# Hybrid SSD and attention encoder layer on 8 cores: one late weight split and four loads in other places

## The chip, the cores and the metric

One Trainium2 chip, eight cores, the same program on each. The metric is the device time in microseconds of the slowest core. Every core computes 128 of the 1,024 tokens of the output, and reads all weights and all of x for itself; no data pass between the cores.

## The reference, cut to what matters

```python
h = rmsnorm(x, pre_mix_norm)
z, xBC, dtf, dtb, q, k, v, gate_a, gate_b = split(h @ w_in)        # 1024 -> 8768 columns
xs, B, C = split(silu(depthwise_conv(xBC, 5 taps)))
y = rmsnorm((bidirectional_ssd(xs, ...) + D * xs) * silu(z), ssd_norm)
y_ssd = y @ w_ssd_proj                                              # 2048 x 1024
y_attn = windowed_gqa(q, k, v, sink) @ w_attn_proj                  # 1024 x 1024
mix = (sigmoid(gate_a) * y_ssd + sigmoid(gate_b) * y_attn) @ w_out  # 1024 x 1024
x1 = x + rmsnorm(mix, post_mix_norm)
h2 = rmsnorm(x1, pre_ffn_norm)
g, u = split(h2 @ w_ffn_in)                                         # 1024 x 5632
out = x1 + rmsnorm((silu(g) * u) @ w_ffn_out, post_ffn_norm)        # 2816 x 1024
```

All in float32.

## The kernel before

Each matrix product is made of three products of rounded parts: every operand is split into a high half (a cast to fp32r) and a low half (value minus high half), and TensorE adds high x high, high x low and low x high. ScalarE makes the high half of a weight piece, VectorE the low half, in place of the raw piece. The engines run programs written out by hand, each in strict order, and meet at semaphores. The SyncE queue (SP) issues all weight transfers in the order of the pieces.

**Stage 1** has 76 weight pieces of 128 x 1024 (512 KB): `PIECES`, with the place of each in `PIECE`. They are k and v; the 20 convolution tiles (`("tile", i)`, i from 0 to 19), one for each step, with q, C, z and gate pieces (`"zg"`) between them, four behind each tile from tile 13 on; and the eight pieces of the attention projection, `("attn", 0)` to `("attn", 7)`, last. Raw pieces land in a ring of `RAW1` = 7 slots (`wraw`), so SP may issue piece n once piece n - 7 is done (`piece_done`). The very last, attn 7, has a place of its own, `last_raw`, in 4 KB of region r1. SP issues it ahead of tile 16, once the four pv products of the attention (`pv_done`, which stand on TensorE ahead of step 13) are made. `conv_done` counts finished convolutions, each four taps on VectorE at L926, over `praw`, two buffers at r3.

**Stage 2** has 45 late pieces of 128 x 2048 (1 MB): `LATE`, numbered by `LPIECE`: ssd 0 to 7 are 0 to 7, out 0 to 3 are 8 to 11, the six ffn blocks are 12 to 33 (four each, the last two), ffn_out 34 to 44. Here a ring has `RAW2` = 9 raw slots: SP may issue piece m once `late_done` has reached m - 8. ScalarE's `late_hi(m)` waits for the landing and for piece m - 5 to be done, and runs `LEAD2` = 4 pieces ahead of TensorE; VectorE's `late_lo(m)` follows it. A piece is 12 matmuls of 512 columns on TensorE.

The order around the change is this. Behind its four stage 2 `out` pieces TensorE runs `keep_warm` matmuls on ones (L1439), then eight transposes of x1 (L1826), more `keep_warm`, then ffn block 0. On ScalarE there follow each other: `late_hi` of pieces 12 to 15 (for out 0 to 3, plus the lead), then `norm_root` of mix, which squares the two PSUM banks of mix into sums (L771 and L773), the scaled copies `h2_hi`, the square of x1, its root, a table load for Silu, and `late_hi(16)`. On VectorE: `late_lo` up to piece 14, waits for `post` and `x_res`, `normed` (which scales mix by the row `post[0]` and adds `x_res`, giving x1, L1327), `h2_lo`, the reciprocal, and `late_lo(15)`.

On SP `x_res` (x of the core's own tokens) and both rows of `post` (the norm weights, each spread over 128 partitions) are issued behind late piece 14, the rows once `late_done` is 8. Both rows share one semaphore, and both are awaited ahead of the norm of mix. `square_y` (L626) makes the sum of squares of y; its scrap output `junk_y` shares its place with `last_raw` and `x_res`. `state_move` copies the last SSD state from PSUM (L531); the state matmuls are at L1516.

Of the kernel before, what the change touches and what calls it, by code (L numbers as in the profile page):

```python
# [17 lines left out]
ALU = mybir.AluOpType  # L18
ACT = mybir.ActivationFunctionType
# [5 lines left out]
P = 128  # L25
# [120 lines left out]
def build_program():  # L146
# [89 lines left out]
    wlo = [at(f"wlo{j}", [P, 1024], ring + j * 4 * K, F32R) for j in range(RAW1)]  # L236
    last_raw = at("last_raw", [P, 1024], r1 + 16 * K)
    last_lo = at("last_lo", [P, 1024], r1 + 16 * K, F32R)

# [18 lines left out]
    y_hi = at("y_hi", [P, XT, CHUNK], r3, F32R)  # L258
    y_lo = at("y_lo", [P, XT, CHUNK], r3c, F32R)
    y_attn = at("y_attn", [P, D], r2 + 8 * K)  # L260
    merged = at("merged", [P, D], r2 + 12 * K)
# [5 lines left out]
    x_res = at("x_res", [P, D], r1 + 16 * K)  # L267
    junk_y = at("junk_y", [P, D], r1 + 16 * K)
    h2_hi = at("h2_hi", [P, KT, CHUNK], r3, F32R)
# [73 lines left out]
    with block:  # L343
# [3 lines left out]
        def _(sp):  # L347
# [23 lines left out]
            for n in range(5, NP1 - 1):  # L371
                if n == PIECE["tile", 16]:
                    sp.wait_ge(S("pv_done"), KV)
                    sp.dma_start(last_raw[:], wp1_d[NP1 - 1]).then_inc(S("last_landed"), 16)
                piece(n)


            sp.wait_ge(S("piece_done"), PIECE["zg", 3, KT - 1] + 1)

            def late(m):  # L380
# [5 lines left out]
            for m in range(NP2):  # L386
                late(m)
                if m == LPIECE["ffn", 0, 2]:
                    sp.wait_ge(S("y_squared"), 3)
                    sp.dma_start(x_res[:], xres_d).then_inc(S("x_res_landed"), 16)  # L390
                    sp.wait_ge(S("late_done"), LPIECE["out", 0])
                    for j in range(2):
                        sp.dma_start(post[j][:], post_d[j:j + 1, :].to_broadcast((P, D))).then_inc(S("post_landed"), 16)
            for j in range(2):
# [60 lines left out]
        def _(act):  # L455
# [303 lines left out]
            def y_high(t):  # L759
                act.wait_ge(S("y_turned"), t // 4 + 1)  # L760
                sc.activation(y_hi[:, t, :], ps[:, 3 + t // 4 % 2, (t % 4) * P:(t % 4 + 1) * P], ACT.Copy,
                              scale=cols[:, COL_SSD + t:COL_SSD + t + 1]).then_inc(S("y_hi_done"), 1)
# [80 lines left out]
        def _(dve):  # L843
# [432 lines left out]
            def y_low(t):  # L1276
                dve.wait_ge(S("y_hi_done"), 4 * (t // 4) + 4)
                ve.scalar_tensor_tensor(y_lo[:, t, :], ps[:, 3 + t // 4 % 2, (t % 4) * P:(t % 4 + 1) * P],
                                        cols[:, COL_SSD + t:COL_SSD + t + 1], y_hi[:, t, :].bitcast(F32), ALU.mult, ALU.subtract
                                        ).then_inc(S("y_lo_done"), 1)  # L1280
# [68 lines left out]

            dve.wait_ge(S("post_landed"), 32)  # L1350
            dve.wait_ge(S("x_res_landed"), 16)
# [27 lines left out]
            for m in range(FT // 2):  # L1379
                late_lo(LPIECE["ffn_out", m] + LEAD2)  # L1380
                if m == 2:
                    f_low(5)

            normed(6, 12, post[1], x1, result, "ffn", "result_done")


        @block.tensor
        def _(pe):
# [368 lines left out]
            def late(name, a_hi, a_lo, outs, first, last, k0, per, by_bank=False):  # L1757

                m = LPIECE[name]
                pe.wait_ge(S("l_lo_done"), m + 1)  # L1760
                w = 2048 // per
                if by_bank:
                    for b, (dst, c) in enumerate(outs):
                        for j in range(per):
                            cs = slice(j * w + c.start, j * w + c.stop)
                            ins = by_tokens([(dst, cs)], a_hi[:, k0 + j, :], a_lo[:, k0 + j, :], lhi[m % RING2], llo[m % RAW2],
                                            False, j == per - 1)
                        if b == 0:
                            ins.then_inc(S("half_done"), 1)
                    ins.then_inc(S("late_done"), 1)  # L1770
                    return
                for j in range(per):
                    k = k0 + j
                    ins = by_tokens([(dst, slice(j * w + c.start, j * w + c.stop)) for dst, c in outs], a_hi[:, k, :], a_lo[:, k, :],
                                    lhi[m % RING2], llo[m % RAW2], first and j == 0, last and j == per - 1)
                ins.then_inc(S("late_done"), 1)

            def ssd_out(m):
                pe.wait_ge(S("y_lo_done"), 2 * m + 2)
                late(("ssd", m), y_hi, y_lo, [(ps[:, 6 + b, :], two_banks[b]) for b in range(2)], m == 0, m == XT // 2 - 1, 2 * m, 2,  # L1780
                     by_bank=m == XT // 2 - 1)
# [35 lines left out]
            for m in range(KT // 2):  # L1817
                pe.wait_ge(S("m_lo_done"), m // 2 + 1)
                late(("out", m), m_hi, m_lo, [(ps[:, 2 + b, :], two_banks[b]) for b in range(2)], m == 0, m == KT // 2 - 1, 2 * m, 2,
                     by_bank=m == KT // 2 - 1)  # L1820
# [17 lines left out]
            for n, w in enumerate(FBLK):  # L1838
# [3 lines left out]
                for m in range(KT // per):  # L1842
                    pe.wait_ge(S("h2_lo_done"), (m + 1) * per)
                    b = 2 + 2 * (n % 2)
                    late(("ffn", n, m), h2_hi, h2_lo, [(ps[:, b, 0:w], slice(0, w)), (ps[:, b + 1, 0:w], slice(w, 2 * w))],
                         m == 0, m == KT // per - 1, m * per, per)
# [4 lines left out]
            for m in range(FT // 2):  # L1851
                if m == 2:
                    turn_f(5)
                pe.wait_ge(S("f_lo_done"), m // 2 + 1)
                late(("ffn_out", m), f_hi, f_lo, [(ps[:, 6 + b, :], two_banks[b]) for b in range(2)], m == 0, m == FT // 2 - 1, 2 * m, 2,
                     by_bank=m == FT // 2 - 1)
# [95 lines left out]
```

## Time and profile before

| | us |
|---|---|
| median of 2 runs | 621.88 (620.36 and 623.40) |
| the profiled execution, whole | 620.69 |
| its span, slowest core (4) | 619.1 |
| spans of cores 0 to 7 | 616.6, 614.4, 613.9, 617.9, 619.1, 615.3, 609.5, 614.8 |
| TensorE busy on core 4 | 585.2 (95%) |
| VectorE, ScalarE busy | 497.7 (80%), 346.2 (56%) |
| weights read from HBM on core 4 | 97.45 MB |

A span runs from the first to the last instruction of one core, and times in the views count from its start. Views are of core 4 unless another is named. Shares of busy time are means over stages with different limits; what one edit is worth is read from the stage in which it lies. The granted clock is 1.00 at TensorE's full speed. The program's h2 and x1 appear in the views as `h` and `x`.

### The profile page before, as it was taken

To read this page: it belongs to the slowest core of one execution; us is meant where nothing else is said; L and a number is where in the kernel's file an instruction comes from. 1 tells how busy PE (TensorE), PEld (TensorE's weight loads), DVE (VectorE), ACT (ScalarE), POOL (GpSimd) and SP (SyncE) were. 2 spreads that over 40 slices of the span, in tenths; PEclk is the share of its full clock that TensorE was granted. 3 is DMA by queue.
4 is the path that set the end of the run, shared out by engine and by line. 5 is a ranking of instruction groups with operands and counts; after the bars stand their busy time and mean duration, and the time that the engine had idled before them with its cause. 6 is when DMAs were issued, how large, how long until landed. Compare 5 with 4: busy or idle time off the path is not lost.

```text
span 619.1 us, 8825 instructions; the slowest of 8 cores (609.5 to 619.1 us)
## 1 busy us (share of the span) xinstructions
PE 585.2 (95%) x2792; PEld 478.1 (77%) x2792; DVE 497.7 (80%) x716; ACT 346.2 (56%) x460; POOL 27.6 (4%) x30
## 2 busy tenths in 40 slices
PE   7999999998999999999999999999799887999996
PEld 3978877777768787788888788888587665888885
DVE  3794898999948688587895977898998886888884
ACT  4763338446516345352454634484787837777871
POOL 1000000020200010020010020001000000000000
PEclk9989999999989999899999999999899996999999
DMA  8942245522011113121247446553899997999980
GB/s 222 292 163 65 52 156 144 99 53 50 8 61 35 35 35 69 35 64 41 74 131 190 156 85 182 170 168 74 242 309 338 339 319 258 320 329 330 346 297 34
DMA packets 22157, 98.58 MB, mean 159 GB/s; under 512 B 2464, under 2 KB 2784, under 8 KB 16352
## 3 DMA queue, kind: packets, MB, share of 16 engines
q1 hardware_dynamic: 19728, 93.79, 47.6%
q10 hardware_dynamic: 2384, 4.23, 4.9%
q8 instruction: 23, 0.38, 0.3%
q14 instruction: 22, 0.18, 0.1%
HBM read 97.45 MB, written 0.56 MB: 158 GB/s over the span
## 4 chain that ended last, share of the span: by engine, by line
PE 65%; DVE 12%; DMA 12%; issue 5%; ACT 3%; SPq 2%; DVEq 0%; ACTq 0%
PE ps L1404 9%; PE ps L1406 8%; PE ps L1405 8%; PE ps L1412 8%; PE ps L1413 8%; PE ps L1415 8%; DMA lraw<-wp 6%; DVE cacc L926 5%; PE ps L1516 4%; DMA xr<-xt 3%; DMA wraw<-wp 3%; PE ps L1502 3%; PE ps L1467 1%; PE ps L1638 1%; PE ps L1534 1%
## 5 line engine op out<-in xcount | busy, mean ns | idle before, releaser
L1404 PE MATMUL ps<-h_all,whi 128*128 128x512 f32 x320 | 129.7, 405 | 0.0
L1405 PE MATMUL ps<-h_all,whi 128*128 128x512 f32 x320 | 126.5, 395 | 0.0
L1406 PE MATMUL ps<-h_all,wlo 128*128 128x512 f32 x320 | 126.5, 395 | 0.0
L926 DVE SCALAR_TENSOR_TENSOR cacc<-praw,cols_sb,cacc 128x1024 f32<-128x1024 f32 x80 | 109.1, 1364 | 12.9 <-ACT cacc L503 4.7
L1273 DVE TENSOR_TENSOR llo<-lraw,lhi 128x2048 fp32r<-128x2048 f32 x45 | 102.2, 2289 | 12.6 <-ACT lhi L757 12.3
L757 ACT CAST lhi<-lraw 128x2048 fp32r<-128x2048 f32 x45 | 85.8, 1913 | 34.0 <-DMA lraw<-wp 26.3
L466 ACT CAST whi<-wraw 128x1024 fp32r<-128x1024 f32 x75 | 76.4, 1044 | 43.4 <-PE ps L1406 18.7
L907 DVE TENSOR_TENSOR wlo<-wraw,whi 128x1024 fp32r<-128x1024 f32 x75 | 89.6, 1224 | 12.8 <-ACT whi L466 12.3
L1404 PEld LDWEIGHTS ps<-h_all,whi 128*128 128x128 f32 x320 | 61.2, 191 | 17.0 <-issue 4.8
L1406 PEld LDWEIGHTS ps<-h_all,wlo 128*128 128x128 f32 x320 | 61.2, 191 | 13.3
L1405 PEld LDWEIGHTS ps<-h_all,whi 128*128 128x128 f32 x320 | 61.4, 192 | 12.4 <-issue 0.2
L503 ACT ACTIVATE cacc<-praw,cols_sb 128x1024 f32<-128x1024 f32 x20 | 25.0, 1252 | 67.7 <-DVE praw L895 37.5
L895 DVE TENSOR_TENSOR praw<-ps,rrow 128x512 f32<-128x512 f32 x40 | 27.3, 687 | 31.1 <-PE ps L1406 26.5
L517 ACT ACTIVATE cacc<-cacc 128x1024 f32<-128x1024 f32 x20 | 21.1, 1057 | 40.5 <-DVE cacc L926 40.5
L1412 PE MATMUL ps<-lhi,h_hi 128*128 128x512 f32 (+1 forms) x96 | 36.8, 387 | 0.0
L1516 PE MATMUL ps<-xw,b_dir 128*128 128x256 f32 x160 | 35.8, 379 | 0.0
L1413 PE MATMUL ps<-llo,h_hi 128*128 128x512 f32 (+1 forms) x96 | 35.6, 374 | 0.0
L1412 PE MATMUL ps<-whi,h_all 128*128 128x512 f32 x80 | 32.6, 407 | 3.1 <-DVE wlo L907 2.8
L1516 PEld LDWEIGHTS ps<-xw,b_dir 128*128 128x128 f32 x160 | 30.3, 190 | 4.4
L1413 PE MATMUL ps<-wlo,h_all 128*128 128x512 f32 x80 | 31.9, 399 | 0.0
L441 POOL TENSOR_TENSOR seg<-seg,dt_tri 128x512 f32<-128x512 f32 x8 | 13.3, 1660 | 404.2 <-ACT seg L555 344.9
L1415 PE MATMUL ps<-lhi,h_lo 128*128 128x512 f32 (+1 forms) x96 | 27.9, 372 | 0.0
(234 smaller groups left out, 955.2 us busy)
## 6 DMA issues: line engine op xcount, KB each, us to landing
lraw<-wp SPq DMA_DIRECT2D x45, 1024.0 KB, 14.2
wraw<-wp SPq DMA_DIRECT2D x75, 512.0 KB, 5.7
xr<-xt SPq DMA_DIRECT2D x8, 512.0 KB, 14.6
seg<-cum_d ACTq DMA_DIRECT2D x16, 256.0 KB, 6.8
post<-post SPq DMA_DIRECT2D x2, 512.0 KB, 15.6
last_raw<-wp SPq DMA_DIRECT2D x1, 512.0 KB, 7.4
x_res<-x_own SPq DMA_DIRECT2D x1, 512.0 KB, 17.7
out<-result SPq DMA_DIRECT2D x2, 256.0 KB, 2.1
```

Of the source, the lines that this page charges most:

```text
L466: sc.copy(whi[n % RING1][:], raw_of(n)[:]).then_inc(S("w_hi_done"), 1)
L757: sc.copy(lhi[m % RING2][:], lraw[m % RAW2][:]).then_inc(S("l_hi_done"), 1)
L907: ve.tensor_tensor(lo_of(n)[:], raw_of(n)[:], whi[n % RING1][:].bitcast(F32), ALU.subtract).then_inc(S("w_lo_done"), 1)
L926: ins = ve.scalar_tensor_tensor(dst[:], src[:, :, j:j + CHUNK], w(j), dst[:], ALU.mult, ALU.add)
L1273: ve.tensor_tensor(llo[m % RAW2][:], lraw[m % RAW2][:], lhi[m % RING2][:].bitcast(F32), ALU.subtract).then_inc(S("l_lo_done"), 1)
L1404: te.matmul(dst, wh[:, w], cols_(h_hi, k), start=k == 0, stop=False, skip_group_check=True)
L1405: te.matmul(dst, wh[:, w], cols_(h_lo, k), start=False, stop=False, skip_group_check=True)
L1406: ins = te.matmul(dst, wl[:, w], cols_(h_hi, k), start=False, stop=k == KT - 1, skip_group_check=True)
L1412: te.matmul(dst, a_hi, w_hi[:, c], start=first, stop=False, skip_group_check=True)
L1413: te.matmul(dst, a_hi, w_lo[:, c], start=False, stop=False, skip_group_check=True)
L1415: ins = te.matmul(dst, a_lo, w_hi[:, c], start=False, stop=last, skip_group_check=True)
L1516: ins = te.matmul(ps[:, 5, d * 256:(d + 1) * 256], b_dir[:, d, j, :], xw[:, j, :], start=first, stop=j == others[-1], skip_group_check=True)
```

## The change

1. `late_hi(15)`, the sixteenth late high half, moves on ScalarE from ahead of the norm of mix to behind the root of x1, ahead of the Silu table load.
2. `x_res` is loaded in stage 1, ahead of tile 15, once `pv_done` allows it; it is no longer issued behind late piece 14.
3. `post[0]` is issued behind late piece 15 (`late_done` at 8 as before), `post[1]` behind the last late piece. VectorE waits for one ahead of the norm of mix, for the other ahead of the norm of ffn.
4. The last attention piece is issued ahead of attn 0 instead of ahead of tile 16, and waits for `conv_done` of 19 instead of `pv_done`. It lands in r3, over the first `praw` buffer. So that y_hi's first eight tiles do not touch it, y_hi is stored in mirrored order (`y_hi_at`).
5. `junk_y` moves to r1. `square_y` no longer waits for the last attention piece, and `state_move(PAIRS - 1)` moves ahead of its first two calls.

```diff
@@ buffers
-    last_raw = at("last_raw", [P, 1024], r1 + 16 * K)
-    last_lo = at("last_lo", [P, 1024], r1 + 16 * K, F32R)
+    last_raw = at("last_raw", [P, 1024], r3)
+    last_lo = at("last_lo", [P, 1024], r3, F32R)
+    def y_hi_at(t):
+
+        return y_hi[:, XT - 1 - t, :]
-    junk_y = at("junk_y", [P, D], r1 + 16 * K)
+    junk_y = at("junk_y", [P, D], r1)
@@ SP
             for n in range(5, NP1 - 1):
-                if n == PIECE["tile", 16]:
+                if n == PIECE["tile", 15]:
                     sp.wait_ge(S("pv_done"), KV)
+                    sp.dma_start(x_res[:], xres_d).then_inc(S("x_res_landed"), 16)
+                if n == PIECE["attn", 0]:
+                    sp.wait_ge(S("conv_done"), STEPS - 1)
                     sp.dma_start(last_raw[:], wp1_d[NP1 - 1]).then_inc(S("last_landed"), 16)
                 piece(n)
...
+            def post_load(j):
+
+                sp.dma_start(post[j][:], post_d[j:j + 1, :].to_broadcast((P, D))).then_inc(S("post_landed"), 16)
...
             for m in range(NP2):
                 late(m)
-                if m == LPIECE["ffn", 0, 2]:
-                    sp.wait_ge(S("y_squared"), 3)
-                    sp.dma_start(x_res[:], xres_d).then_inc(S("x_res_landed"), 16)
+                if m == LPIECE["ffn", 0, 3]:
                     sp.wait_ge(S("late_done"), LPIECE["out", 0])
-                    for j in range(2):
-                        sp.dma_start(post[j][:], post_d[j:j + 1, :].to_broadcast((P, D))).then_inc(S("post_landed"), 16)
+                    post_load(0)
+            post_load(1)
@@ ScalarE
             def square_y(part, c0, c1):
-                act.wait_ge(S("piece_done"), NP1)
...
+            state_move(PAIRS - 1)
             square_y(0, 0, D)
             square_y(1, D, (PAIRS - 1) * 256)
-            state_move(PAIRS - 1)
...
-            for m in range(KT // 2):
+            for m in range(KT // 2 - 1):
                 late_hi(LPIECE["out", m] + LEAD2)
             norm_root(2, 5, "mix", LPIECE["out", KT // 2 - 1] + 1)
...
             root(10, "x1")
+            late_hi(LPIECE["out", KT // 2 - 1] + LEAD2)
             load_table(ACT.Silu)
@@ VectorE
-            dve.wait_ge(S("post_landed"), 32)
+            dve.wait_ge(S("post_landed"), 16)
             dve.wait_ge(S("x_res_landed"), 16)
             normed(2, 5, post[0], x_res, x1, "mix", "x1_done")
...
+            dve.wait_ge(S("post_landed"), 32)
             normed(6, 12, post[1], x1, result, "ffn", "result_done")
```

The reads and writes of y_hi and of TensorE's operands go through `y_hi_at` in the same way.

## Rows read from the trace of the kernel before

**Rows 1.** The page, its first line

```profile
span 619.1 us, 8825 instructions; the slowest of 8 cores (609.5 to 619.1 us)
...
```

**Rows 2.** Chain of waits, 489 to 512 us: start, duration (us), link

```profile
...
490.55 19.27 DMA lraw<-wp
...
```

**Rows 3.** Timeline, 500 to 522 us: start, duration, engine, line, operation, tiles, [idle before]

```profile
...
500.88 1.92 ACT L757 CAST lhi<-lraw 128x2048 fp32r<-128x2048 f32 x1 [1.12 <-DMA lraw<-wp]
...
505.75 2.74 PE L1439 MATMUL ps<-ones 128*128 128x512 f32 x6
...
509.95 1.90 ACT L757 CAST lhi<-lraw 128x2048 fp32r<-128x2048 f32 x1 [7.16 <-DMA lraw<-wp]
...
512.33 0.59 ACT L773 ACTIVATE junk<-ps 128x512 f32<-128x512 f32 x1
...
514.13 1.42 DVE L1327 SCALAR_TENSOR_TENSOR x<-scaled,stat,x_res 128x512 f32<-128x512 f32 x2 [0.17 <-DVE stat L1324]
...
515.03 1.94 PE L1826 MATMUL ps<-ident,x 128*128 128x128 f32 x8 [6.55 <-DVE x L1327]
...
516.76 3.62 PE L1439 MATMUL ps<-ones 128*128 128x512 f32 x4
...
520.11 1.28 ACT L513 ACT_TABLE_LOAD   x1
...
```

**Rows 4.** Late weight tile, issue of piece 21 at 523.95 us: durations in ns, and landing

```profile
...
L385 SPq DMA_DIRECT2D lraw<-wp x1: 327/327/327, 524.0 to 524.0; - x1
...
DMA to landing us min/median/max: 6.2/6.2/6.2
```

**Rows 5.** Late weight tile, casts and subtractions: ns min/median/max, first and last start

```profile
...
L757 ACT CAST lhi<-lraw x45: 1893/1914/1959, 457.0 to 602.9; 128x2048 fp32r<-128x2048 f32 x45
L1273 DVE TENSOR_TENSOR llo<-lraw,lhi x45: 2281/2293/2295, 459.1 to 604.9; 128x2048 fp32r<-128x2048 f32 x45
...
```

**Rows 6.** Chain of waits, 600 to 619 us

```profile
...
613.60 0.70 ACT junk L773 x2
...
```

**Rows 7.** Windows: length, busy us of each engine, granted clock, DMA share, GB/s

```profile
...
435.00:438.00 3.00, 0.59 (x3) 0.16 (x1) 2.90 (x3) 1.06 (x2) 0.00 (x0) 1.00 1.05 259
440.00:442.00 2.00, 2.00 (x6) 1.61 (x5) 2.00 (x3) 2.00 (x4) 0.00 (x0) 0.50 0.42 160
490.00:500.00 10.00, 8.19 (x36) 5.79 (x35) 8.19 (x8) 7.21 (x6) 0.00 (x0) 1.00 0.96 328
511.00:515.00 4.00, 0.00 (x0) 0.00 (x1) 2.29 (x6) 2.31 (x6) 0.00 (x0) 0.50 1.00 338
560.00:600.00 40.00, 40.00 (x208) 34.11 (x207) 33.36 (x22) 29.39 (x22) 0.00 (x0) 1.00 1.00 345
...
```

**Rows 8.** Timeline, TensorE alone, 450 to 492 us

```profile
...
452.91 1.03 PE L1754 MATMUL ps<-ident,y 128*128 128x128 f32 x8
...
489.35 1.88 PE L1439 MATMUL ps<-ones 128*128 128x512 f32 x4
...
```

**Rows 9.** Timeline, ScalarE alone, 315 to 333 us

```profile
...
316.50 1.05 ACT L466 CAST whi<-wraw 128x1024 fp32r<-128x1024 f32 x1 [1.67 <-DMA wraw<-wp]
...
331.30 1.99 ACT L466 CAST whi<-wraw 128x1024 fp32r<-128x1024 f32 x2
```

**Rows 10.** Timeline, VectorE alone, 415 to 423 us

```profile
...
415.46 6.68 DVE L926 SCALAR_TENSOR_TENSOR cacc<-praw,cols_sb,cacc 128x1024 f32<-128x1024 f32 x4
...
```

**Rows 11.** Stage 1 weight tile, issue of attn 0 at 432.95 us

```profile
...
L351 SPq DMA_DIRECT2D wraw<-wp x1: 327/327/327, 432.9 to 432.9; - x1
...
```

**Rows 12.** Timeline, TensorE alone, 459 to 464 us

```profile
...
459.31 4.48 PE L1516 MATMUL ps<-xw,b_dir 128*128 128x256 f32 x20
...
```

**Rows 13.** Cores: span and mean granted clock

```profile
...
core 3: 617.9 us, clock 0.980
...
```

**Rows 14.** Waits of TensorE on core 3, 440 to 619 us: us, times, longest

```profile
...
PE ps L1826 <- DVE x L1327: 5.8, 1, 5.8
...
```

**Rows 15.** Late weight tile on core 3: casts

```profile
...
L757 ACT CAST lhi<-lraw x45: 1896/1914/1956, 458.4 to 600.9; 128x2048 fp32r<-128x2048 f32 x45
...
```

More of the change, by code:

```diff
@@ L760, in y_high @@
                 act.wait_ge(S("y_turned"), t // 4 + 1)
-                sc.activation(y_hi[:, t, :], ps[:, 3 + t // 4 % 2, (t % 4) * P:(t % 4 + 1) * P], ACT.Copy,
+                sc.activation(y_hi_at(t), ps[:, 3 + t // 4 % 2, (t % 4) * P:(t % 4 + 1) * P], ACT.Copy,
                               scale=cols[:, COL_SSD + t:COL_SSD + t + 1]).then_inc(S("y_hi_done"), 1)
@@ L1278, in y_low @@
                 ve.scalar_tensor_tensor(y_lo[:, t, :], ps[:, 3 + t // 4 % 2, (t % 4) * P:(t % 4 + 1) * P],
-                                        cols[:, COL_SSD + t:COL_SSD + t + 1], y_hi[:, t, :].bitcast(F32), ALU.mult, ALU.subtract
+                                        cols[:, COL_SSD + t:COL_SSD + t + 1], y_hi_at(t).bitcast(F32), ALU.mult, ALU.subtract
                                         ).then_inc(S("y_lo_done"), 1)
@@ L1765, in late @@
                             cs = slice(j * w + c.start, j * w + c.stop)
-                            ins = by_tokens([(dst, cs)], a_hi[:, k0 + j, :], a_lo[:, k0 + j, :], lhi[m % RING2], llo[m % RAW2],
+                            ins = by_tokens([(dst, cs)], a_hi(k0 + j), a_lo[:, k0 + j, :], lhi[m % RING2], llo[m % RAW2],
                                             False, j == per - 1)
@@ L1773, in late @@
                     k = k0 + j
-                    ins = by_tokens([(dst, slice(j * w + c.start, j * w + c.stop)) for dst, c in outs], a_hi[:, k, :], a_lo[:, k, :],
+                    ins = by_tokens([(dst, slice(j * w + c.start, j * w + c.stop)) for dst, c in outs], a_hi(k), a_lo[:, k, :],
                                     lhi[m % RING2], llo[m % RAW2], first and j == 0, last and j == per - 1)
@@ L1779, in ssd_out @@
                 pe.wait_ge(S("y_lo_done"), 2 * m + 2)
-                late(("ssd", m), y_hi, y_lo, [(ps[:, 6 + b, :], two_banks[b]) for b in range(2)], m == 0, m == XT // 2 - 1, 2 * m, 2,
+                late(("ssd", m), y_hi_at, y_lo, [(ps[:, 6 + b, :], two_banks[b]) for b in range(2)], m == 0, m == XT // 2 - 1, 2 * m, 2,
                      by_bank=m == XT // 2 - 1)
@@ L1818, in _ @@
                 pe.wait_ge(S("m_lo_done"), m // 2 + 1)
-                late(("out", m), m_hi, m_lo, [(ps[:, 2 + b, :], two_banks[b]) for b in range(2)], m == 0, m == KT // 2 - 1, 2 * m, 2,
+                late(("out", m), lambda k: m_hi[:, k, :], m_lo, [(ps[:, 2 + b, :], two_banks[b]) for b in range(2)], m == 0, m == KT // 2 - 1, 2 * m, 2,
                      by_bank=m == KT // 2 - 1)
@@ L1844, in _ @@
                     b = 2 + 2 * (n % 2)
-                    late(("ffn", n, m), h2_hi, h2_lo, [(ps[:, b, 0:w], slice(0, w)), (ps[:, b + 1, 0:w], slice(w, 2 * w))],
+                    late(("ffn", n, m), lambda k: h2_hi[:, k, :], h2_lo, [(ps[:, b, 0:w], slice(0, w)), (ps[:, b + 1, 0:w], slice(w, 2 * w))],
                          m == 0, m == KT // per - 1, m * per, per)
@@ L1854, in _ @@
                 pe.wait_ge(S("f_lo_done"), m // 2 + 1)
-                late(("ffn_out", m), f_hi, f_lo, [(ps[:, 6 + b, :], two_banks[b]) for b in range(2)], m == 0, m == FT // 2 - 1, 2 * m, 2,
+                late(("ffn_out", m), lambda k: f_hi[:, k, :], f_lo, [(ps[:, 6 + b, :], two_banks[b]) for b in range(2)], m == 0, m == FT // 2 - 1, 2 * m, 2,
                      by_bank=m == FT // 2 - 1)
```

## Prediction, made before the changed kernel was run

> **What bounds the kernel now.** I read the page first for the size of the run [rows 1], then the chain of waits from 490 us on, because the changed lines lie there; its longest link names what to look at [rows 2]. It is the transfer of late piece 15 (the sixteenth): issued at 490.55, landed 19.27 us later, at 509.82.
>
> The timeline of 500 to 522 us shows who needed it [rows 3]. Piece 15 feeds the first ffn block, so nobody should need it yet. But ScalarE's program is one line of instructions, and the high half of piece 15 stands in it ahead of `norm_root`. TensorE had ended `out` at 505.75, where the keep-warm matmuls begin. The second square of mix began only at 512.33, behind the cast at 509.95, which had idled 7.16 us for its landing. x1 follows at 514.13, and the transposes of x1 at 515.03, before which TensorE had idled 6.55 us.
>
> There is a second limit underneath. Late piece 14 landed just ahead of its cast at 500.88, at about 500.8; piece 21 was issued at 524.0 and landed after 6.2, at 530.2 [rows 3, 4]. Piece 15 took 19.27 us because of the queue in front of it; the one in front of 21 is empty. DMA had run dry while TensorE stood still. From there on it never catches up by much. The last cast (piece 44) begins at 602.9, right behind its landing at about 602.8, and its low half ends at 604.9 + 2.3 = 607.2 [rows 5]. So from piece 21 to piece 44 DMA needs (602.8 - 530.2) / 23 = 3.16 us each. TensorE goes from the end of the keep-warm at 516.76 + 3.62 = 520.4 [rows 3] to 613.6 [rows 6] for 33 pieces, turns included: 2.82 us each. TensorE is the quicker one and lives on a lead built up earlier. Its last piece begins at 613.6 - 2.8 = 610.8, which is 3.6 us after the low half is ready. A gain of TensorE's beyond 3.6 us is therefore worth something only if the landings move too.
>
> **The change, part by part.** (a) *The sixteenth high half goes behind root(x1).* ScalarE then reaches `norm_root` with nothing but `half_done` and `late_done` to wait for. The second square can begin as soon as `out` ends, at about 506.1, where it began at 512.33: 6.2 us. The chain behind it is 515.03 - 512.33 = 2.7 us [rows 3], so the transposes begin at 508.8; the keep-warm ends at 505.75 + 2.74 = 508.5. TensorE's idle time shrinks from 6.55 to 0.3 us.
>
> (b) *What goes with the idle time is the half clock.* In 511 to 515, where TensorE does nothing, the granted clock is 0.50, which is 1.2 GHz of 2.4 [rows 7]. The eight transposes behind it take 1.94 us and the keep-warm 3.62 us, 3.41 of it behind the transposes' end [rows 3]. At full clock eight transposes took 1.03 and four keep-warm matmuls 1.88 us [rows 8]. That is 0.9 + 1.5, and two more ffn matmuls ran at half clock at some 0.2 each: 2.8 us. Ahead of `out` TensorE was busy for 8.19 of 10 us, an idle of 1.8, and the clock stayed at its full level, 1.00 in 490 to 500 [rows 7]; so will it over 0.3 us. TensorE's side of the sum: 6.2 + 2.8 = 9.0 us; core 4 would end at 619.1 - 9.0 = 610.1.
>
> Does the moved cast hurt where it now stands? From the start of the transposes the root is done at 520.1 - 515.0 = 5.1 us at half clock, where the table load of 1.28 begins [rows 3], and about 4.6 at full (the first four transposes take half as long). The cast of 1.9 ends at 6.5, the table load at 7.8, and the low half of 2.3 ends at 8.9 us. TensorE asks for piece 15 at 2.7 + 3 x 2.8 = 11. Piece 16 is split by 7.9 + 1.9 + 2.3 = 12.1, asked for at 13.9. Cover 2.1 and 1.8 us; from there on both engines need at most 2.3 us a piece [rows 5] against 2.82. I take nothing. Without that cover each us would count once.
>
> (c) *x_res goes into step 15.* On SP it stands ahead of tile 15's issue. Its wait, for the pv products, stands on TensorE ahead of step 13, so it holds nothing. What it delays is tile 15 and the pieces behind it, by one transfer of 512 KB, 1.6 us. The piece in front of it is the one for which ScalarE waited 1.67 us at 316.50; tile 15's own cast is in the pair at 331.30, 14.8 us later [rows 9]. Nothing in this step. Between the landings of 14 (500.8) and 15 (509.8) lie 9.0 us: 3.16 are piece 15's, 5.9 those of x_res and the two post rows, which stood in the queue between them. By size each is half a piece, 1.6 us; by this gap 2.0, and if x_res takes 1.6, a row takes 2.15.
>
> (d) *post in two parts.* The row for mix comes behind piece 15, the one for ffn behind piece 44. One of them leaves the stream's middle. At the end it has until about 604, and behind landing 44 (598, below) it lands by about 600. The one that stays sets a new deadline: piece 15 lands at 500.8 + 3.2 = 504.0, the row 1.6 to 2.2 later, at 505.6 to 506.2. VectorE scales the first half while ScalarE squares the second, so it needs the row at about 506.1 to keep the chain of 2.7 us. Cost 0 to 0.1 us, which I take as 0; each us of delay beyond counts once.
>
> (e) *The last attention piece is issued at attn 0, not at tile 16.* SP's wait is for the nineteenth convolution, whose four taps end at 415.46 + 6.68 = 422.1, and attn 0 was issued at 432.9 [rows 10, 11]; queued behind SP's wait would be all seven other attention pieces, so this cover of 11 us matters. The transfer of 1.6 us then runs in front of attn 0 to 6 and of the late stream. DMA's busy share in 440 to 442 is 0.42, and what it moved is 160 GB/s against 345 later on [rows 7]: 1.1 us of room in these two alone. The rest of the transfer has to find room before the late stream opens. I take 0; the bound above is 1.6 us, if the room comes too early or late to be used, and then the whole late stream is 1.6 us later.
>
> (f) *square_y.* The wait for the last attention piece goes, but `state_move`, now ahead, waits for the state matmuls that follow it on TensorE (459.31 + 4.48 = 463.8) [rows 12], a us before ScalarE is through with the third late cast. Same instructions, same end: 0. The mirrored order of y_hi is a matter of addresses: 0. Without the cover the bound is 1 us.
>
> **The sum.** DMA's side: landing 44 was at 602.8. Out go x_res and one post row, 3.2 by size and 4.0 by the gap, and the dry spell: from 500.8 to 530.2 are 29.4 us, of which seven pieces take 22.1 and the three others 5.9, so DMA stood 1.4. Piece 21 will be issued at 514, with the queue still full. That is 4.6 to 5.4, say 5.0: 597.8. From a landing to the end of the span it takes 4.4 for the halves [rows 5], 2.8 for the piece, 619.1 - 613.6 = 5.5 for the tail [rows 1, 6], 0.2 between them: 12.9. DMA's side gives 610.7, TensorE's 610.1 for core 4; the later one counts. Core 3 (617.9) had 5.8 us of idle time and its last cast begins at 600.9 [rows 13 to 15]. TensorE's side: 617.9 - 5.5 - 2.8 = 609.6. DMA's side: 600.8 - 3.6 + 12.9 = 610.1, with no dry spell assumed. So the slowest core ends near 610.7, 8.4 us earlier. The profiled execution took 620.69 us; 620.69 - 8.4 = 612.3. The median of the runs shown is 621.88, 1.2 above it, and gives 613.5. I say 613.
>
> DMA moved 345 GB/s in 560 to 600 us [rows 7], 3.04 us for 1.05 MB. The Trainium skill, "DMA: Bandwidth & Descriptors", section Specifications, puts the limit of one core's HBM traffic at about 358 GB/s, estimated 2.93 us. The trace is close below it. By the rule alone the last landing would come some 7 us sooner than at 3.16 and TensorE's side would decide alone, 0.6 us below my sum.
>
> **Rivals.** *The stream is later by the attention piece* (part e at its upper bound): the end is landing-bound, so 1.6 us come back, 614.6. For it: SP issues attn 3 to 6 only as pieces end, so the room can pass unused. Against: the share of 0.42. Chance 0.15.
>
> *The mix row is the new wait.* If post[0] lands 2 to 3 us after 506.1, TensorE idles 2.5 to 3.5 us. TensorE was busy for 0.59 of the 3 us from 435 to 438, and the granted clock of 440 to 442 was 0.50 [rows 7], so the 2.8 us of part b would be lost as well: 5 to 6 us on TensorE's side, of which 0.6 are hidden under DMA's: 613 + 4.5 = 617.5. For it: the row sits behind a full queue, and its price is only known to 0.6 us. Chance 0.15.
>
> *The change does nothing for the time*: the gain of (a) is swallowed because the landings, not TensorE, decide. That would need landings unmoved at 602.8 + 12.9 = 615.7, and even that is 3 us better than before; 0.04 for 619 to 623.
>
> *Slower than before.* TensorE, now within a us of the landings, is stopped after every piece, and the clock falls to 0.50 as in 440 to 442. Each us at half clock loses half a us, so it decides once such spells add up to 17 us. For that the short gaps would have to act like the one of 2.4 us, and that of 1.8 did not. Over 623: 0.03.
>
> *More than the sum*: TensorE's side decides on all cores, and the start of the stream gains as well, under 610.5: 0.08.
>
> **Numbers.** My forecast, 610.5 to 615, has 0.55. Two per cent is about what a measurement of this kernel can tell from no change: below 609.4 is faster (0.06), above 634.3 slower. That would take 43 us of half clock in the slower rival: 0.01; within 2%: 0.93. The range 610 to 618.5 takes in the two middle rivals.
>
> **What would show it.** (a) the second square of mix within 0.5 us of `out`'s end, and TensorE's idle before the x1 transposes under 1 us; (b) granted clock 1.00 there, transposes in about 1 us; (c) the cast at 316.50 unmoved; (d) scaled waits for ScalarE, not for a DMA; (e) landing 0 of the late stream near 456; then landing 44 near 598, and its low half followed at once by TensorE. The forecast is wrong if the idle stays above 2 us, if landing 44 comes after 600, or if TensorE waits in the ffn blocks.

## The result and the profile after

| | before | changed |
|---|---|---|
| median of all runs | 628.46 us (27 runs) | 618.08 us (28 runs) |
| ratio of the undisturbed runs | 1 | 0.9913, 95% interval 0.9887 to 0.994 |
| profiled execution: slowest core, median core | 619.1 (core 4), 615.1 | 613.8 (core 0), 611.3 |
| last late piece landed, median core | 599.3 | 595.5 |

The ratio is that of executions in which neither die of the chip ran at a lowered clock; the plain medians mix both kinds, and half of their distance comes from that. The change makes the kernel faster by 0.6 to 1.1%. On the 621.88 us that stood before the prediction that is 5.4 us, where the sum had 8.4; the stages of the median core, below, show 3.8. The single number would be 621.88 x 0.9913 = 616.5; forecast were 613, a range of 610 to 618.5 and a chance of 0.93 for less than 2%.

In short: the second square of mix no longer waits, but VectorE, which feeds the same step, is still 2.2 us away from it, so about two thirds of the forecast gain arrive.

The line of the page on the span, and two on its DMA issues:

```profile
span 613.8 us, 8823 instructions; the slowest of 8 cores (608.2 to 613.8 us)
...
post<-post SPq DMA_DIRECT2D x2, 512.0 KB, 14.3
x_res<-x_own SPq DMA_DIRECT2D x1, 512.0 KB, 8.0
...
```

The timeline of the changed kernel's slowest core (0) in the stretch that answers to [rows 3], first ScalarE's part of it:

```profile
...
505.93 0.60 ACT L781 ACTIVATE junk<-ps 128x512 f32<-128x512 f32 x1 [0.67 <-PE ps L1425]
...
515.50 1.91 ACT L765 CAST lhi<-lraw 128x2048 fp32r<-128x2048 f32 x1
517.43 1.28 ACT L522 ACT_TABLE_LOAD   x1
...
```

VectorE's part:

```profile
...
494.96 13.29 DVE L1282 TENSOR_TENSOR llo<-lraw,lhi 128x2048 fp32r<-128x2048 f32 x6
508.17 0.14 DVE L1328 TENSOR_SCALAR stat<-stat 128x1 f32<-128x1 f32 x1
508.24 0.68 DVE L1329 TENSOR_TENSOR scaled<-ps,post 128x512 f32<-128x512 f32 x1
...
509.75 1.42 DVE L1336 SCALAR_TENSOR_TENSOR x<-scaled,stat,x_res 128x512 f32<-128x512 f32 x2 [0.17 <-DVE stat L1333]
...
```

And TensorE's:

```profile
...
505.67 2.74 PE L1449 MATMUL ps<-ones 128*128 128x512 f32 x6
510.65 1.81 PE L1836 MATMUL ps<-ident,x 128*128 128x128 f32 x8 [2.25 <-DVE x L1336]
512.25 3.19 PE L1449 MATMUL ps<-ones 128*128 128x512 f32 x4
...
```

ScalarE does what was forecast: the second square of mix begins at 505.93, 0.3 us behind the end of `out`, and the sixteenth cast runs at 515.50 without harm. But VectorE takes its first step for the norm only at 508.17. From 494.96 on it has been making six low halves without a break, those of pieces 9 to 14. That wait was there before the change too, one step behind the other. The timeline of VectorE of the kernel before, 501 to 512 us, has this row:

```profile
...
499.44 8.89 DVE L1273 TENSOR_TENSOR llo<-lraw,lhi 128x2048 fp32r<-128x2048 f32 x4
...
```

It ends at 508.33, 2.2 us behind the 506.1 from which the prediction let VectorE scale. So 2.2 us of idle time stay on TensorE, and with them, on this core, the half clock. Windows of core 0 (columns as in [rows 7]):

```profile
...
508.00:511.00 3.00, 0.75 (x4) 0.38 (x4) 2.83 (x7) 0.29 (x1) 0.00 (x0) 1.00 1.01 366
511.00:515.00 4.00, 4.00 (x12) 2.17 (x11) 2.21 (x9) 3.31 (x10) 0.00 (x0) 0.57 0.99 340
...
```

Windows of core 3 of the same execution:

```profile
...
507.00:511.00 4.00, 1.91 (x5) 0.57 (x3) 3.83 (x7) 0.41 (x3) 0.00 (x0) 1.00 1.02 340
511.00:513.00 2.00, 1.82 (x10) 1.44 (x11) 0.69 (x2) 1.05 (x5) 0.00 (x0) 1.00 0.92 299
...
```

Core 3 had 2.3 us of idle time and kept the full clock, as core 6 did; the other six fell to half. The landings, in the view of [rows 5] for core 0:

```profile
...
L765 ACT CAST lhi<-lraw x45: 1891/1913/1954, 455.0 to 596.3; 128x2048 fp32r<-128x2048 f32 x45
L1282 DVE TENSOR_TENSOR llo<-lraw,lhi x45: 2281/2291/2295, 457.1 to 598.3; 128x2048 fp32r<-128x2048 f32 x45
...
```

Since time is that of the slowest core, and which core that is changes from run to run (the first matmul of the `ssd` pieces begins at 458.9 us on one core of the kernel before and at 465.3 on another, and in other runs other cores are late), I read the experiments by stages on all eight cores. The table is worked out from the timelines of each core; medians over the cores, in us. "Mix" runs from the start of the last matmul of `out` to the first x1 transpose, "to ffn" from there to the first ffn matmul, "ffn" from there to the start of the last matmul of ffn_out; "waits in ffn" is TensorE's idle time in it, smallest to largest over the cores. "Late stage" runs from the first matmul of the `ssd` pieces to the end of the span. Each row is one profiled execution.

| | mix | idle in it | to ffn | cores at half clock | ffn | waits in ffn | late stage |
|---|---|---|---|---|---|---|---|
| before | 8.7 | 5.0 to 6.5 | 4.1 | 8 | 92.9 | 0 | 152.3 |
| changed | 5.2 | 2.2 to 2.3 | 3.8 | 6 | 92.9 | 0 to 0.3 | 148.9 |
| e1 high half alone | 5.2 | 2.2 to 2.3 | 3.4 | 4 | 94.4 | 0 to 3.1 | 149.6 |
| e2 loads alone | 5.2 | 0.6 to 2.3 | 3.0 | 3 | 92.6 | 0 | 148.4 |
| e3 low half behind | 4.2 | 0.9 to 2.4 | 2.9 | 0 | 93.4 | 0 to 1.8 | 148.2 |
| e4 more keep-warm | 5.2 | 0.5 to 0.6 | 2.9 | 0 | 92.7 | 0 to 1.3 | 147.6 |
| e15 low half, row ahead | 3.1 | 0.1 | 2.9 | 0 | 94.2 | 0 to 2.3 | 147.3 |
| e13 e15 with f_tok ahead | 3.1 | 0.1 | 3.0 | 0 | 93.5 | 0 to 0.9 | 146.1 |
| e14 e1 with f_tok ahead | 5.2 | 2.2 to 2.3 | 3.4 | 4 | 93.1 | 0 to 0.8 | 149.1 |

### The profile page after: what moved, and what is told of

It is laid out like the page before. It is cut to its first block, busy times and chain, and to the rows that moved or that the text cites. A ratio compares the mean times of both kernels' runs of the same rounds, so it can differ in the third digit from the quotient of the medians.

```text
span 613.8 us, 8823 instructions; the slowest of 8 cores (608.2 to 613.8 us)
## 1 busy us (share of the span) xinstructions
PE 583.9 (95%) x2792; PEld 476.8 (78%) x2792; DVE 497.1 (81%) x716; ACT 345.0 (56%) x460; POOL 28.2 (5%) x30
## 4 chain that ended last, share of the span: by engine, by line
PE 61%; DVE 18%; issue 7%; DMA 7%; ACT 4%; SPq 1%; DVEq 1%; ACTq 0%
PE ps L1414 8%; PE ps L1416 8%; PE ps L1415 8%; PE ps L1422 8%; PE ps L1423 8%; PE ps L1425 7%; DVE cacc L935 5%; PE ps L1526 4%; DMA xr<-xt 3%; DMA lraw<-wp 3%; PE ps L1512 2%; DVE wlo L916 2%; DVE llo L1282 1%; PE ps L1648 1%; PE ps L1544 1%
## 5 line engine op out<-in xcount | busy, mean ns | idle before, releaser
L935 DVE SCALAR_TENSOR_TENSOR cacc<-praw,cols_sb,cacc 128x1024 f32<-128x1024 f32 x80 | 108.9, 1361 | 12.9 <-ACT cacc L512 4.7
## 6 DMA issues: line engine op xcount, KB each, us to landing
xr<-xt SPq DMA_DIRECT2D x8, 512.0 KB, 13.5
post<-post SPq DMA_DIRECT2D x2, 512.0 KB, 14.3
```

The source lines that it names most:

```text
L935: ins = ve.scalar_tensor_tensor(dst[:], src[:, :, j:j + CHUNK], w(j), dst[:], ALU.mult, ALU.add)
```

## The experiments

Theory A, formed from the trace above: behind the cast on ScalarE stood VectorE's queue, so that either of the two large parts of the change frees only what lies between 508.3 and the old 512.3.

**e1: part 1 alone.** The kernel before with

```diff
-            for m in range(KT // 2):
+            for m in range(KT // 2 - 1):
                 late_hi(LPIECE["out", m] + LEAD2)
             norm_root(2, 5, "mix", LPIECE["out", KT // 2 - 1] + 1)
...
             root(10, "x1")
+            late_hi(LPIECE["out", KT // 2 - 1] + LEAD2)
             load_table(ACT.Silu)
```

> The kernel before with part 1 alone: the sixteenth high half behind the root of x1, all loads where they were. Theory A (VectorE's queue sets the norm of mix: its six low halves of pieces 9 to 14 end at about 508.3 in the trace of before, behind the landing of the second norm row at 506.9): the idle of TensorE ahead of the x1 transposes is 2.2 us as in the changed kernel, and the ratio to before is 0.990 to 0.994, the loads being worth nothing. Theory B (the loads matter, because the end is set by landings that now come 3.6 us later than in the changed kernel): the last low half is followed at once by TensorE, ratio 0.995 to 0.998. Theory C (a norm row's landing is what VectorE waits for): the idle is over 3 us, and VectorE's wait ahead of the first scaling ends with a landing.

Measured: ratio 0.9974, 0.9947 to 1.0. The idle ahead of the x1 transposes is 2.2 us, as theory A has it, and the mix stage as short as in the changed kernel. The ratio is theory B's, though not at the place it named. TensorE's waits on core 0, from 500 us on:

```profile
...
PE ps L1837 <- DVE f_tok L1377: 3.1, 1, 3.1
PE ps L1827 <- DVE x L1328: 2.2, 1, 2.2
```

L1837 is the turn of a block's product f_tok. The timeline of the same core, 571 to 579 us, shows why it is late:

```profile
...
572.44 1.91 ACT L757 CAST lhi<-lraw 128x2048 fp32r<-128x2048 f32 x1 [1.38 <-DMA lraw<-wp]
574.25 0.68 ACT L832 ACTIVATE g_act<-ps,stat 128x512 f32<-128x512 f32 x1
574.45 2.29 DVE L1274 TENSOR_TENSOR llo<-lraw,lhi 128x2048 fp32r<-128x2048 f32 x1 [1.00 <-ACT lhi L757]
...
576.66 0.74 DVE L1377 SCALAR_TENSOR_TENSOR f_tok<-ps,stat,g_act 128x512 f32<-128x512 f32 x1
...
577.66 1.09 PE L1837 MATMUL ps<-ident,f_tok 128*128 128x128 f32 x4 [3.06 <-DVE f_tok L1377]
...
```

ScalarE waits for the landing of piece 35, four pieces ahead of TensorE, and only behind its cast comes the Silu (`g_act`) of the block that is just done; on VectorE the low half of 35 stands ahead of f_tok in the same way. The landings, as late as in the kernel before, bite here, nine pieces ahead of the last one. Of the 5.6 us that this core won ahead of the ffn stage (mix 9.4 to 5.2, to ffn 4.4 to 3.0) 3.1 went back in this wait. The half clock behind it (granted 0.50 from 577.6 to 580.0) cost more: the ffn stage of this core took 97.1 us, against 93.8 before.

The kernel before stood close to this deadline. On its core 4 the low half of piece 35 was ready at 580.5, f_tok had its start right there, at 580.4, and TensorE turned f_tok at 582.7. Where TensorE waits for it, as above, the turn comes 1.0 us behind the start of f_tok. So 1.2 us were to spare on this core (1.3 to 3.3 on the others), not the 3.6 us that the prediction read at the last piece.

**e2: the loads alone.** The changed kernel with the two ScalarE lines of e1 put back.

> The changed kernel with part 1 undone: the sixteenth high half is back ahead of the norm of mix, the loads stay moved. Theory A: piece 15 lands 3.2 us behind piece 14, at about 502 to 504, its cast of 1.9 us ends by about 506, while VectorE is busy until 508.2 anyway; the idle of TensorE is again 2.2 to 2.5 us and the ratio to before 0.990 to 0.994, so that either part alone would have done. The forecast's reading (the place of the cast is what counts): the second square begins 1 to 2 us behind the end of the out pieces, idle 3 to 4 us and ratio 0.994 to 0.997. If the loads do nothing at all: idle 5 to 6.5 us, ratio 0.998 to 1.002.

Measured: 0.9946, 0.9913 to 0.9979; idle 2.2 to 2.3 us on seven cores, no waits in the ffn stage. Theory A holds for the idle time, the forecast's reading does not: with the sixteenth cast ahead of the norm, as in the kernel before, TensorE waits no longer than in the changed kernel. Rows of ScalarE and VectorE on the slowest core (1):

```profile
...
509.77 1.92 ACT L765 CAST lhi<-lraw 128x2048 fp32r<-128x2048 f32 x1 [1.68 <-DMA lraw<-wp]
511.59 0.58 ACT L779 ACTIVATE junk<-ps 128x512 f32<-128x512 f32 x1
...
512.17 0.58 ACT L781 ACTIVATE junk<-ps 128x512 f32<-128x512 f32 x1
...
513.77 0.14 DVE L1327 TENSOR_SCALAR stat<-stat 128x1 f32<-128x1 f32 x1
...
```

The cast begins as soon as piece 15 has landed, and the squares are over at 512.8, a full microsecond ahead of VectorE. By the stages the move of the cast is worth nothing once the loads are moved: the late stage of the median core takes 148.4 us in e2 and 148.9 in the changed kernel. The ratios (0.9946 and 0.9913, intervals that overlap) neither show that nor exclude a loss of some 0.3%. It is the other way round too only in part: e1 has the short mix stage, but not the landings, and its interval lies above that of the changed kernel. So the sentence of theory A that either part alone would have done is wrong for e1.

**e3: the low half of piece 14 behind the norm.** The changed kernel with

```diff
-            for m in range(KT // 2 - 1):
+            for m in range(KT // 2 - 2):
                 late_lo(LPIECE["out", m] + LEAD2)
...
+            late_lo(LPIECE["out", KT // 2 - 2] + LEAD2)
             late_lo(LPIECE["out", KT // 2 - 1] + LEAD2)
```

> The changed kernel with one more move: VectorE makes the low half of piece 14 behind the reciprocal of x1, ahead of that of piece 15, and no longer ahead of the norm of mix. Theory A: VectorE is free at 506.0, the idle of TensorE ahead of the transposes falls from 2.2 to under 0.6 us, the granted clock stays at 1.00 there on all cores, the transposes take about 1.0 us and not 1.8: 1.8 us and 2.5 us, ratio to before 0.983 to 0.987. Rival (the end is set by the landings): the idle is gone, but the last low half is followed at once by TensorE and the ratio stays at 0.989 to 0.992. Rival (TensorE then waits for the low half of piece 14 in the first ffn block): an idle of 1 us or more appears there, ratio 0.987 to 0.990.

Measured: 0.9913, 0.9888 to 0.9938, the changed kernel's own ratio; theory A, with 0.983 to 0.987 and an idle under 0.6 us, missed both. The idle falls on six cores, to 0.9 to 1.5 us, and is 2.3 and 2.4 on the other two; the clock is full on all cores. VectorE's row on core 0 names what it waits for now, and on the other seven it is the same:

```profile
...
508.93 0.15 DVE L1328 TENSOR_SCALAR stat<-stat 128x1 f32<-128x1 f32 x1 [2.25 <-DMA post<-post]
...
```

That is the rival of the prediction, the mix row as the new wait, once VectorE is free to feel it. And waits of up to 1.8 us turned up at L1847, the turn of f_tok, as in e1.

**e4: longer keep-warm.** The changed kernel with

```diff
-            keep_warm(5, 3)
+            keep_warm(5, 5)
             for t in range(KT):
```

> The changed kernel with five keep-warm matmuls instead of three between the out pieces and the x1 transposes: two more of 0.91 us each fill 1.8 of the 2.2 us in which TensorE stands idle, and nothing else changes. If the idle time is what lowers the granted clock there: clock 1.00, transposes 1.0 us, keep-warm behind them 1.9, ratio to before 0.986 to 0.989 (2.5 us on those six of eight cores that had the half clock). If the clock falls for another reason: 0.50 as before and the ratio of the changed kernel, 0.990 to 0.993.

Measured: 0.991, 0.9877 to 0.9944. Idle 0.5 to 0.6 us, and the clock behind it full on eight cores of eight. Windows of core 0, where the changed kernel had 0.57:

```profile
...
508.00:511.00 3.00, 2.94 (x13) 1.72 (x13) 1.50 (x5) 2.16 (x9) 0.00 (x0) 1.00 1.02 325
511.00:513.00 2.00, 2.00 (x10) 1.65 (x10) 1.48 (x7) 1.65 (x5) 0.00 (x0) 1.00 0.98 295
...
```

Nothing was changed but that two matmuls fill the idle time, and the clock stays up on all cores. So the fall needs the idle time; it does not follow from it each time, as cores 3 and 6 of the changed kernel show. The way to the ffn stage shrinks from 3.8 to 2.9 us, less than the 2.5 I had written, and three cores give 0.7 to 1.3 us back at the turn of f_tok. The ratio forecast for this case, 0.986 to 0.989, was missed, and the time does not tell e4 from the changed kernel.

Theory D, from e1, e3 and e4: time won ahead of the ffn stage is lost at the turns of f_tok of blocks 4 and 5, because a look-ahead piece stands in front of Silu and f_tok. Theory E: the landings would take it back wherever one waits.

**e5, e9, e14: the order of blocks 4 and 5.** e1 with the last look-ahead piece of the two blocks behind Silu and f_tok:

```diff
                 for m in range(pieces):
-                    late_hi(LPIECE["ffn", n, m] + LEAD2)
+                    if m < pieces - 1 or n < 4:
+                        late_hi(LPIECE["ffn", n, m] + LEAD2)
...
                               ).then_inc(S("g_done"), 1)
+                if n >= 4:
+                    late_hi(LPIECE["ffn", n, pieces - 1] + LEAD2)
```

and the same for `late_lo` around f_tok on VectorE.

> The kernel before with part 1 alone, as in e1_hi_alone, and in ffn blocks 4 and 5 ScalarE and VectorE now make the halves of the last look-ahead piece (35 and 37) behind the Silu of the block and the product f_tok, and no longer ahead of them. In e1_hi_alone TensorE stood idle for 0.3 to 3.1 us ahead of the turns of f_tok on six cores, each time behind piece 35 or 37, whose landing was late. Theory D (f_tok queues behind a piece that TensorE does not need for four more pieces): these idles are under 0.3 us on every core with landings as late as before, and the ratio is 0.991 to 0.994. Theory E (landings set the end, wherever one waits): the idle moves to the late pieces themselves, 36 to 44, and the ratio stays at 0.996 to 0.998.

> e5_hi_order once more: in its first run the granted clock was 0.90 to 0.92 on all cores of the chip, the ffn stage took 106 us and not 93, TensorE was slower than the landings, and no core had a wait of the kind asked about. On a chip with the clock of the other runs (0.98), theory D: idles ahead of the turns of f_tok under 0.3 us on every core, ratio 0.991 to 0.994. Theory E: idle of 1 to 3 us somewhere in the ffn stage, ratio 0.996 to 0.998.

> e5_hi_order once more, for the same reason. In e1_hi_alone, its counterpart, six cores had 0.3 to 3.1 us of idle time ahead of the turns of f_tok. Theory D: under 0.3 us on every core, ratio 0.991 to 0.994. Theory E: idle of 1 to 3 us elsewhere in the ffn stage, ratio 0.996 to 0.998.

e5 and e9 told nothing on this question, since that chip ran TensorE at a lower clock in the ffn stage. The window of 560 to 600 us of e5's slowest core:

```profile
...
560.00:600.00 40.00, 40.00 (x186) 34.52 (x185) 29.80 (x19) 24.57 (x19) 0.00 (x0) 0.81 1.00 328
...
```

The ffn stage took 106 us there, the last piece was split 8 us ahead of its use, and no core had a wait in the stage. No ratio came out of either run. e14 ran with a clock of 0.98 or more on six cores, and its ffn stage took 93: idle ahead of the turns of f_tok on none of the eight, and 0.3 to 0.8 us on three cores elsewhere, in ffn_out. Its ratio, 0.9873 with 0.9736 to 1.001, says little, and its late stage (149.1 us) is only 0.5 us shorter than that of e1. TensorE's waits on core 6, where e1 had 1.9 us at the turns:

```profile
...
PE ps L1833 <- DVE x L1331: 2.3, 1, 2.3
PE ps L1419 <- DVE llo L1277: 0.5, 1, 0.5
```

Theory D holds for the place of the waits, and for the largest of them: up to 3.1 us in e1, up to 0.8 here. What is left is theory E's: TensorE arrives at the late pieces just as they are split. That the new order wins time is not shown by this pair.

**e6, e10, e15: the mix row ahead of piece 15**, on top of e3:

```diff
             for m in range(NP2):
-                late(m)
                 if m == LPIECE["ffn", 0, 3]:
                     sp.wait_ge(S("late_done"), LPIECE["out", 0])
                     post_load(0)
+                late(m)
```

> e3_low_behind, with the norm row of mix issued ahead of late piece 15 and no longer behind it. In e3 the row landed at 503 to 509 us, up to 2.7 us after VectorE was free, and 0.9 to 2.4 us of idle time were left. If the row is what was waited for: it lands some 3 us earlier, and the idle ahead of the x1 transposes is under 0.6 us on all cores, clock 1.00. If something else is (ScalarE's squares, or VectorE's low half of piece 13): idle still 0.9 us or more. Theory D expects what is won here to come back in part as idle time ahead of the turns of f_tok, 0.5 to 2 us on most cores, so that the ratio is 0.987 to 0.991.

> e6_low_post once more, for the same reason. Its first run showed an idle of 0.0 to 0.1 us ahead of the x1 transposes on all eight cores. Expected again, on a chip at 0.98; and now, by theory D, 0.5 to 2 us of idle ahead of the turns of f_tok on most cores, and a ratio of 0.985 to 0.990.

> e6_low_post once more, for the same reason. Theory D: idle ahead of the x1 transposes under 0.2 us as in its runs so far, then 0.5 to 2 us of idle ahead of the turns of f_tok on most cores, ratio 0.985 to 0.990.

Measured in all three: 0.0 to 0.1 us of idle ahead of the transposes on every core, mix 3.1 us (up to 3.4 where the clock is 0.81 anyway), and no half clock behind it. That is the mix stage as part (a) of the prediction had it. Ratios 0.9839 (0.9716 to 0.9963) and 0.9872 (0.9792 to 0.9951); e10 gave none. And as theory D has it, e15 pays: 0.5 to 2.3 us on seven cores in the ffn stage, all at the turns of f_tok. Core 3:

```profile
...
PE ps L1847 <- DVE f_tok L1386: 2.3, 1, 2.3
```

**e7, e11, e13, e16: all three together**, e6 with the order of e5.

> e6_low_post with the order of e5_hi_order in ffn blocks 4 and 5: all three waits taken away, none of the computation. Theory D: no idle over 0.5 us behind the out pieces on any core, the ffn stage takes 92.5 us on each, median span 607 to 609 us, ratio 0.982 to 0.986. Theory E (landings set the end): piece 44 lands at about 596 at the median, 12.9 us ahead of the end, so 609 and idle time of 1 to 2 us in ffn_out, ratio 0.986 to 0.990.

> e7_low_post_order once more, for the same reason. Theory D: no idle over 0.5 us behind the out pieces, ffn stage 92.5 us, median span 607 to 609 us, ratio 0.982 to 0.986. Theory E: 1 to 2 us of idle in the ffn stage, piece 44 split just as TensorE wants it, ratio 0.986 to 0.990.

> e7_low_post_order once more, asked for on a chip whose granted clock is 0.98 and not 0.91, since at 0.91 TensorE is slower than the landings all through the ffn stage. Theory D: no idle over 0.5 us behind the out pieces, ffn stage 92.5 us, median span 607 to 609 us, ratio 0.982 to 0.986. Theory E (landings set the end): 1 to 2 us of idle in the ffn stage, ratio 0.986 to 0.990.

> The kernel of e13 beside the changed kernel, for a narrower interval: e13 had 0.9851 with 0.9747 to 0.9954. By the stages, idle 0.1 instead of 2.2 us ahead of the x1 transposes, full clock behind it, idle in the ffn stage up to 0.9 us, end set by the last landing plus 13 us: ratio 0.983 to 0.988.

Ratios 0.9825 (0.9694 to 0.9955), 0.9906 (0.9812 to 1.0001), 0.9851 (0.9747 to 0.9954), 0.976 (0.9671 to 0.9848). In e7 and e11 TensorE had no wait behind the transposes, at a clock near 0.82 in an ffn stage of 98 to 107 us. In e13 three cores have no wait over 0.1 us behind the transposes, and the others 0.5 to 0.9 us: on four of them at the low halves of the last pieces, on core 2 for the most part at a turn of f_tok. The ffn stage took 93.5 us, so e13 lies between theory D (no idle over 0.5, 92.5 us) and theory E (1 to 2 us of idle). Core 6, the slowest, its waits and its casts:

```profile
...
PE ps L1429 <- DVE llo L1285: 0.6, 2, 0.4
```

```profile
...
L765 ACT CAST lhi<-lraw x45: 1894/1913/1966, 458.8 to 598.6; 128x2048 fp32r<-128x2048 f32 x45
L1285 DVE TENSOR_TENSOR llo<-lraw,lhi x45: 2279/2292/2295, 460.8 to 600.6; 128x2048 fp32r<-128x2048 f32 x45
...
```

Landing 598.5 + 12.9 = 611.4 against a span of 611.9: on this core the landings now set the end, by the sum of the prediction. The median core takes 608.6 us, against 611.3 of the changed kernel and 615.1 before; its late stage takes 146.1, against 148.9 and 152.3. This version is faster than the kernel before (the intervals of e7, e13 and e16 lie under 1). That it beats the changed kernel too is what the stages say; the interval of e13 overlaps that of the changed kernel.

**e8, e12, e17: the changed kernel again**, beside the others.

> The changed kernel itself, beside the others on the same chip. Idle of 2.2 us ahead of the x1 transposes on every core as in its first profile, the granted clock at either level behind it from core to core (half on six of eight then); ratio 0.988 to 0.994.

> The changed kernel beside these three, on the same chip: ratio 0.988 to 0.994, idle of 2.2 us ahead of the x1 transposes on every core. What e11 gains over it is, by the stages of its first profile, 2.1 us of idle time and 1 us of half clock: 0.5% of the time.

> The changed kernel beside it: idle 2.2 us on every core, half clock behind it on some, end 1 to 5 us behind the last low half; ratio 0.989 to 0.994, so 0.3 to 0.6% behind e16.

Ratios 0.9895 (0.9717 to 1.0073) and 0.9958 (0.9925 to 0.9991), e12 without one. In e17 the idle is 2.2 to 2.3 us on each core. In e12 it is so on six cores and 1.2 to 1.3 on the two that were at 0.81 there already, and in e8 it is 0.6 to 2.3, again with cores at 0.81. So the idle forecast for every core held in e17 alone.

e16 and e17 shared a chip: 0.976 against 0.9958 is the order forecast, by more than forecast (0.3 to 0.6%). But the two can't be compared so. In the profiled executions two cores of e16 had the clock of 0.81 in the ffn stage and six of e17. In three of the four executions that count for e16 no core had a mean clock under 0.97; in all that count for e17 and for the kernel before on that chip some cores had 0.96 or less. So most of the 2% can be the clock's and not the program's. The cores with full clock in both profiled executions say by how much the late stage differs: 144.6 to 145.2 us on six of e16, 148.3 and 148.8 on two of e17.

## Why the prediction was right or wrong

*What bounds.* Right as far as the chain went: ScalarE's cast, waiting for piece 15, held the norm of mix. The mistake is in what follows from it. The chain names the last of several who were late; I took the next one to be `out` itself. The prediction named an idle above 2 us as the sign that it is wrong, and the idle is 2.2 us.

*(a), the step that failed.* "The second square can begin as soon as `out` ends", and it does (0.3 us). But "the chain behind it is 2.7 us" took a chain measured when VectorE stood idle for a case in which it does not. The term was 6.2 us; measured are 3.5 at the median core, 4.4 for core 4. e3 and e15 show the missing 2.2 us to be VectorE's low half of piece 14, and behind that the row. Only with both gone is the mix stage 3.1 us, 5.6 below before.

*(b).* The term of 2.8 us hung on (a). The half clock stayed on six of eight cores. e4 shows the mechanism right: fill the idle time, and all eight are at 1.00. Its size is 4.1 - 2.9 = 1.2 us at the median core plus 0.3 of the ffn stage, 1.5 and 1.1 only on a core like 4, on which the sum was made.

*The moved cast.* Harmless, as worked out. e2 adds that leaving it where it was costs TensorE no idle time either, which the prediction missed: with three transfers fewer ahead of it piece 15 is cast before VectorE is free.

*(c) and (e).* Free, as taken. x_res landed 8.0 us after its issue; the piece ahead of it landed at 312.9 on core 0 and was cast at 313.9 without a wait. From the issue of the last stage 1 piece to the landing of piece 14 there are 54.4 us before and 54.3 after (medians), and the first matmul of the late stage comes at 461.9, against 462.7 before: the stream did not become later, so that rival falls.

*(d).* The row landed at 505.3 on core 0, 0.6 us ahead of the second square. It was no wait in the changed kernel, because VectorE came still later; in e3 it was, up to 2.4 us of idle. The rival named the right object. The term that was mis-sized is the row's price: it landed 1.5 to 3.4 us behind piece 15 in the changed kernel and 2.8 to 4.3 in e3, where 1.6 to 2.2 was said.

*(f).* Nothing to be seen of it, as taken.

*The sum.* Landings: piece 44 came 3.8 us earlier at the median core; on core 4 it came 9.0 earlier, where 5.0 was said. The 12.9 us from a landing to the end became 13.2 to 13.5 on six of the eight cores of e13, and 14.3 on the other two. The cover of 3.6 us, read at the last piece, was wrong: e1 shows a deadline at piece 35, and there core 4 of the kernel before had 1.2 us to spare. In the changed kernel both misses nearly cancel: since TensorE won less, the earlier deadline cost 0.3 us on one core and nothing on the others.

*Luck.* Core 4, for which the sum was made, ended at 610.2, close to the 610.7 of the sum. That is no proof of the sum: its late stage became 6.8 us shorter, where 8.4 was said, and in this execution it began 2.2 us earlier for reasons that the sum does not hold. The slowest core was another one, at 613.8. And 616.5 lies in the range of 610 to 618.5 only because the range was made wide for two rivals, neither of which is what happened.

*The slower rival* did not come: in e13 TensorE meets the landings, with gaps of 0.5 us and less, and the clock stays at 1.00.

*The rate of the stream.* While DMA was busy without a break, from 520 to 590 us in the changed kernel (DMA share 0.99 to 1.00), the eight cores drew 331 to 340 GB/s each; core 4 before had 345 in 560 to 600. The sum by measured landings was the one to use. The Trainium skill, "DMA: Bandwidth & Descriptors", section Specifications, gives about 358 GB/s for one core, and over these stretches no core reached it.

## What to carry to other kernels

When a chain shows one engine waiting, look at what every other engine that feeds the same step is doing until then, and take the latest of these as the new start. For a rate-bound stream, look for the first instruction that stands behind a look-ahead item in a queue; it, and not the last item, sets how much the stream may lag. And when two edits aim at the same wait, run each alone: here the stages show no worth of the one beside the other.

## What was not expected of the hardware

An idle of 2.2 to 2.4 us on TensorE lowers the clock on some cores and not on others: on six of eight in the changed kernel and again in e17, four of eight in e1 and in e14, three of seven in e2, two of six in e12, none of the two in e3. The same program, the same idle time, another level of the clock. On three cores that ran at 0.81 ahead of it (e5, e8, e9) an idle of 1.6 to 1.7 us was followed by the half clock; on core 4 of e8, with 1.8, it was not. Behind less than 1.5 us it never fell to half in any of these executions.

In e5 to e12 the granted clock was 0.81 through most of the dense ffn stage on most cores, and the stage took 106 us instead of 93; 106 / 93 = 1.14 is what it cost this stage. In e16 two cores had it and in e17, on the same chip, six. The kernel before had lowered clocks beside these runs too, so it does not come with the change. The Trainium skill, "TensorE: Matmul & The Clock Gate", Part 1, tells of a peak-current limit that sets a whole die to 13/16 of the clock once three of its cores run dense matmuls. The level agrees: 13/16 is 0.81. The condition does not: in the changed kernel all eight cores had 1.00 from 520 to 590 us, TensorE busy without a break but for 0.3 us on one core. And in e16 cores 0 and 1 were at 0.81 while 2 and 3, of the same die, were at 1.00. What decides it stays open.
